# Keys, weights and values of the sample attention in another order inside the MLP, with the value pages on GpSimd's queue

### What does this kernel compute?

```python
def layer_out(x, attn, pool, mods, w_out, norm_mlp, w_up, w_down):
    _, _, g1, sh2, sc2, g2 = mods
    x = x + g1 * (jnp.concatenate([attn, pool], axis=-1) @ w_out)
    h = rms_norm(x, norm_mlp) * (1 + sc2) + sh2
    return x + g2 * (jnp.square(jax.nn.relu(h @ w_up)) @ w_down)

def reference(x_prompt, x_sample, cache_k, cache_v, state_pool, page_table, c_prompt, c_sample, ...):
        mods, q, k, v, u = layer_in(xp, c_prompt, w_ada[l], b_ada[l], norm_mix[l], w_in[l])
        attn = moba_prompt(q, k, v, rel_bias)
        pool = multi_pool(u, 0, w_pool[l], pool_scale[l])
        xp = layer_out(xp, attn, pool, mods, w_out[l], norm_mlp[l], w_up[l], w_down[l])
        ...
        attn = moba_sample(q, k, v, cache_k, cache_v, l, page_table, rel_bias)
        ...
        xs = layer_out(xs, attn, pool, mods, w_out[l], norm_mlp[l], w_up[l], w_down[l])
```

### Which lines change?

In the MLP's steps VectorE turns the next unit of keys ahead of the low halves of weight pieces, in step x = 2 it takes the heads' result earlier, and ScalarE makes the high half of the hidden units ahead of the exponentials. On the sync queue the key pages of a step are issued ahead of the weight pieces. From the MLP on the value pages are issued by GpSimd between its squares, and wait on semaphores of their own (`v_late`). TensorE weighs a unit of values ahead of the MLP's first half of a step, except in step x = 3. The product with the new tokens' values is split into four of 128 columns, one for each quarter of the array.

```diff
@@ -348,6 +349,7 @@
         FD, FP, FC = 3, 5, 12
         WIN_STEPS = 2 * sum(range(1, NG + 1)) + NG * 5
         BANKS = (0, 1, 5, 6)
+        V_LATE = MLP_AT - LAG + 1
 
 
         ADA_FIRST = (2, 3, 0, 1)
@@ -545,6 +547,13 @@
             load_out(1)
             for t in range(END + 1):
                 c, x = (t - MLP_AT) // 8, t % 8
+                if t + 2 < KT_ALL:
+                    if t % 2 == 0:
+                        k_ids = page_ids((t + 2) // UNITS, (t + 2) % UNITS)
+                    load_keys(t + 2, k_ids)
+                if t + 1 < OUT_AT:
+                    load_half(2 * t + 2)
+                    load_half(2 * t + 3)
                 if t == 9:
                     load_part(0)
                     load_part(1)
@@ -563,13 +572,6 @@
                         load_part(8 * c + 7)
                     if x in (4, 5) and c + 1 < N_CH:
                         load_part(8 * c + 8 + x - 4)
-                if t + 2 < KT_ALL:
-                    if t % 2 == 0:
-                        k_ids = page_ids((t + 2) // UNITS, (t + 2) % UNITS)
-                    load_keys(t + 2, k_ids)
-                if t + 1 < OUT_AT:
-                    load_half(2 * t + 2)
-                    load_half(2 * t + 3)
                 if t == KT_ALL + 1:
                     sp.dma_start(nfb, bass.AP(norm_final.tensor, 0, [[0, P], [1, D]])).then_inc(nf_in, 16)
                     sp.wait_ge(kt_ev, QUADS * KT_ALL)
@@ -671,20 +673,40 @@
             pool.dma_start(pool_sample[0, :, STATE - DT:STATE, :], rows_s[1]).then_inc(row_out, 16)
             take_queries(2)
 
-            def squares(c):
-
-                for m in range(HP):
-                    pool.wait_ge(relu_ev, HP * c + m + 1)
-                    pool.tensor_tensor(kT[:, m, :], kT[:, m, :], kT[:, m, :], ALU.mult).then_inc(sqr_ev, 1)
-                    pool.wait_ge(sqr_ev, HP * c + m + 1)
-                    pool.wait_ge(g_high, HP * c + m + 1)
-                    pool.tensor_tensor(g_lo[:, m, :], kT[:, m, :], g_hi[:, m, :], ALU.subtract)\
-                        .then_inc(g_low, 1)
+            def square(c, m):
+
+                pool.wait_ge(relu_ev, HP * c + m + 1)
+                pool.tensor_tensor(kT[:, m, :], kT[:, m, :], kT[:, m, :], ALU.mult).then_inc(sqr_ev, 1)
+                pool.wait_ge(sqr_ev, HP * c + m + 1)
+                pool.wait_ge(g_high, HP * c + m + 1)
+                pool.tensor_tensor(g_lo[:, m, :], kT[:, m, :], g_hi[:, m, :], ALU.subtract).then_inc(g_low, 1)
+
+            v_ids = [None] * (2 * QUADS)
+
+            def read_pages(t):
+                b, u = t // UNITS, t % UNITS
+                _, v_ids[:] = nc.values_load_multi_w_load_instructions(
+                    pages[:, bass.ds(b * PAGES + QUADS * u, 2 * QUADS)], engines=[mybir.EngineType.Pool])
+
+            def values_ahead(t):
+                n = t - LAG + 2
+                if n < KT_ALL:
+                    pool.wait_ge(v_used, n - 1)
+                    if n % 2 == 0:
+                        read_pages(n)
+                    for m in range(QUADS):
+                        pool.dma_start(vring[m::QUADS, n % 2, :, :],
+                                       cv[bass.ds(v_ids[2 * m + n % 2], 1), :, :, :].rearrange("a w q n -> (a w) q n"))\
+                            .then_inc(v_late[n % 2], 16)
 
             take_queries(3)
-            for c in range(N_CH):
-                squares(c)
-                if c + 4 < DB:
+            read_pages(MLP_AT - LAG + 1)
+            for t in range(MLP_AT - 1, END):
+                c, x = (t - MLP_AT) // 8, t % 8
+                if x in (1, 2, 3, 4) and c >= 0:
+                    square(c, x - 1)
+                values_ahead(t)
+                if x == 7 and 4 <= c + 4 < DB:
                     take_queries(c + 4)
 
         @block.scalar
@@ -883,15 +905,13 @@
 
             for t in range(MLP_AT, END):
                 b, c, x = softmax_of(t), (t - MLP_AT) // 8, t % 8
-                if t - LAG + 1 < KT_ALL:
-                    load_values(t - LAG + 1)
                 if x == 0:
                     weights_high(8 * c + 2 if c else 4)
                 if x == 1:
                     relu(c, 0)
+                    hidden_high(c, 0)
                     if b < DB:
                         exps(b)
-                    hidden_high(c, 0)
                     weights_high(8 * c + 3 if c else 5)
                 if x == 2:
                     relu(c, 1)
@@ -1444,14 +1464,14 @@
                 if x == 1:
                     if b < DB:
                         less_max(b)
+                    turn_unit(t + 1)
                     weights_low(8 * c + 3 if c else 5)
-                    turn_unit(t + 1)
                 if x == 2:
                     turn_unit(t + 1)
+                    if 1 <= b <= DB:
+                        own_heads(b - 1)
                     if c:
                         weights_low(8 * c + 4)
-                    if 1 <= b <= DB:
-                        own_heads(b - 1)
                     if b < DB:
                         take_total(b)
                     if c:
@@ -1840,13 +1860,18 @@
                     pe.wait_ge(pT_out, 2 * b + 2)
                     if b:
                         pe.wait_ge(heads_in, b)
-                pe.wait_ge(v_landed[v % 2], 16 * QUADS * (v // 2 + 1))
+                if v < V_LATE:
+                    pe.wait_ge(v_landed[v % 2], 16 * QUADS * (v // 2 + 1))
+                else:
+                    pe.wait_ge(v_late[v % 2], 16 * QUADS * ((v - V_LATE) // 2 + 1))
                 turned = probsT[:, u * P:(u + 1) * P].rearrange("p (r q) -> p q r", q=QUADS)
                 for q in range(QUADS):
-                    last = quarter(4, q, turned[:, q, :], vring[:, v % 2, q, :], u == 0, u == UNITS - 1 and q > 0)
+                    last = quarter(4, q, turned[:, q, :], vring[:, v % 2, q, :], u == 0, False)
                 last.then_inc(v_used, 1)
                 if u == UNITS - 1:
-                    quarter(4, 0, probsT[0:NS, KEYS:], vS, False, True).then_inc(pv, 1)
+                    for q in range(QUADS):
+                        last = quarter(4, q, probsT[0:NS, KEYS:], vS[:, P * q:P * q + P], False, True, P, P * q)
+                    last.then_inc(pv, 1)
 
             def heads(b):
 
@@ -1872,11 +1897,14 @@
                 if t == LAST_STEP:
                     heads(DB - 1)
 
-            def sample_second(t):
-
-                b, x = softmax_of(t), t % 8
+            def sample_weigh(t):
+
                 if 0 <= t - LAG < KT_ALL:
                     weigh_values(t - LAG)
+
+            def sample_total(t):
+
+                b, x = softmax_of(t), t % 8
                 if x == 2 and b < DB:
                     total(b)
 
@@ -2065,12 +2094,13 @@
                     sample_down(i - 1)
                 if i >= 0:
                     sample_up(i)
-                if t % 8 == 4:
-                    sample_second(t)
+                if t % 8 == 3:
                     mlp(t, 0)
+                    sample_weigh(t)
                 else:
+                    sample_weigh(t)
                     mlp(t, 0)
-                    sample_second(t)
+                sample_total(t)
                 if t == TAIL_AT:
                     sample_out()
                 if t == TAIL_AT + 1:
```

More of the change, by code:

```diff
@@ L289, in decoder_step @@
         v_landed = [sem(f"v_landed{i}") for i in range(2)]
+        v_late = [sem(f"v_late{i}") for i in range(2)]
         bias_out, bias_back, row_out, outs, y_out = sems("bias_out bias_back row_out outs y_out")
```

### Where does the old version spend its time?

The page is one execution under the profiler, slowest core; times in us unless marked ns, Lnnn a source line. Parts: engine busy times, 40 slices in busy tenths (PEclk is TensorE's granted clock), DMA queues, the critical chain, the costliest instruction groups (busy, mean ns, idle before and its releaser), DMA issues.

```text
span 984.9 us, 16914 instructions
## 1 busy us (share of the span) xinstructions
PE 902.2 (92%) x6621; PEld 616.8 (63%) x6621; DVE 524.7 (53%) x968; ACT 231.2 (23%) x390; POOL 125.4 (13%) x134
## 2 busy tenths in 40 slices
PE   4699999999899887899899999899899799999896
PEld 3367775555676565666666666666666467675454
DVE  5533314787784766746756766667564232242224
ACT  3242204333220312220320320320220222213102
POOL 0006600000000000210210110110110111202100
PEclk8789999999999889899999999999999799999998
DMA  9902265888688586967977987887875957559992
GB/s 305 345 1 87 86 215 209 303 283 272 191 315 287 174 300 233 348 222 266 370 261 248 376 292 238 353 290 252 335 268 184 351 182 251 180 186 383 398 393 93
DMA packets 133282, 254.25 MB, mean 258 GB/s; under 512 B 10550, under 2 KB 61483, under 8 KB 125003
## 3 DMA queue, kind: packets, MB, share of 16 engines
q1 hardware_dynamic: 95571, 183.54, 53.0%
q10 hardware_dynamic: 36864, 67.13, 19.7%
q0 software_dynamic: 768, 2.51, 0.6%
HBM read 248.57 MB, written 4.75 MB: 257 GB/s over the span
## 4 chain that ended last, share of the span: by engine, by line
PE 70%; DVE 10%; DMA 8%; ACT 3%; issue 3%; ACTq 3%; SPq 1%; POOL 1%; DVEq 0%; POOLq 0%
PE PS L1523 68%; DVE KT L1120 4%; ACTq L849 3%; DMA VR<-in_cache_v_dram 2%; DMA VR<-in_w_up_dram 1%; DMA KR<-in_w_up_dram 1%; DMA KT<-in_w_up_dram 1%; ACT W_split L812 1%; PE PS L1692 1%; DMA W<-in_w_up_dram 1%; DMA X<-in_rel_bias_dram 1%; DMA KR<-in_cache_k_dram 1%; DVE smp L1239 1%; ACT smp L781 1%; PE PS L2098 0%
## 5 line engine op out<-in xcount | busy, mean ns | idle before, releaser
L1523 PE MATMUL PS<-H_split,W_split 128*128 128x512 f32 (+1 forms) x672 | 228.5, 401 | 2.0 <-DVE hT_split L1057 2.0
L1523 PE MATMUL PS<-gT_split,W_split 128*128 128x512 f32 x512 | 172.8, 402 | 3.0 <-POOL kT_split L681 3.0
L1120 DVE STREAM_TRANSPOSE KT<-KR 128x512 f32<-128x512 f32 x256 | 161.3, 680 | 18.7 <-DMA KR<-in_cache_k_dram 18.4
L1523 PEld LDWEIGHTS PS<-H_split,W_split 128*128 128x128 f32 x672 | 128.9, 195 | 50.0 <-issue 25.7
L1523 PE MATMUL PS<-hT_split,W_split 128*128 128x512 f32 (+1 forms) x336 | 131.5, 392 | 0.0
L1523 PEld LDWEIGHTS PS<-gT_split,W_split 128*128 128x128 f32 x512 | 96.1, 188 | 49.6 <-issue 18.7
L1270 DVE TENSOR_TENSOR W_split<-W,W_split 128x1024 fp32r<-128x1024 f32 x64 | 80.9, 1268 | 84.5 <-ACT W_split L812 84.5
L812 ACT ACTIVATE W_split<-W 128x1024 fp32r<-128x1024 f32 x64 | 67.2, 1052 | 230.1 <-DMA W<-in_w_up_dram 132.5
L1523 PE MATMUL PS<-KT,qcur 128*32 128x128 f32 (+1 forms) x2080 | 76.1, 289 | 29.0 <-DVE KT L1120 27.7
L1523 PE MATMUL PS<-kT_split,W_split 128*128 128x512 f32 x256 | 100.3, 392 | 0.0
L1309 DVE SCALAR_TENSOR_TENSOR xT<-PS,mods,xT 128x512 f32<-128x512 f32 x64 | 47.8, 749 | 80.6 <-PE PS L1523 80.6
(11 more groups left out here) (273 smaller groups left out, 963.2 us busy)
## 6 DMA issues: line engine op xcount, KB each, us to landing
KR<-in_cache_k_dram SPq DMA_DIRECT2D x256, 256.0 KB, 4.8
VR<-in_cache_v_dram ACTq DMA_DIRECT2D x256, 256.0 KB, 4.6
W<-in_w_up_dram SPq DMA_DIRECT2D x32, 512.0 KB, 6.7
W<-in_w_down_dram SPq DMA_DIRECT2D x32, 512.0 KB, 6.9
VR<-in_w_ada_dram SPq DMA_DIRECT2D x8, 1024.0 KB, 7.2
smp<-in_w_ada_dram SPq DMA_DIRECT2D x8, 1024.0 KB, 5.9
W<-in_w_in_dram SPq DMA_DIRECT2D x3, 2048.0 KB, 9.0
VR<-in_w_up_dram SPq DMA_DIRECT2D x3, 2048.0 KB, 10.6
```

The costliest lines, as they stand in the source:

```text
L1120: dve.transpose(ktb[:, t % 2, s, :], kring[:, t % 2, s, :]).then_inc(kt_ev, 1)
L1523: return pe.matmul(out, lhsT, rhs, start=start, stop=stop, **kw)
```

### What were the times without the change?

| what | before |
|---|---|
| median of 3 runs | 983.2 us (982.89 to 991.43) |
| the profiled execution's own time | 986.67 us |
| its span in the profile | 984.9 us |
| TensorE matmul busy | 902.2 us (92%) |
| VectorE busy | 524.7 us (53%) |
| ScalarE busy | 231.2 us (23%) |
| GpSimd busy | 125.4 us (13%) |
| chain that ended last | PE 70%, DVE 10%, DMA 8%, ACT 3% |
| granted TensorE clock, mean | 0.958 |

### Faster or slower?

The kernel now needs 3.4% less time.

The changed kernel takes 953.07 us in the median (951.88 to 954.02, 4 runs) against 984.3 us for the kernel before on the same chip: ratio 0.9661, 95% interval 0.9621 to 0.9700, so 31 us faster, or 3.4% by the ratio. The spans of the two profiles are 984.9 and 952.3 us, 32.6 us apart.

A forecast was written before the change was run, and what follows sets the result against it. TensorE was taken to run nearly without a break from the MLP's start, so only its pauses and dropped matmuls could pay. Credits of 20, 5 and 5 us, less 8, gave net 22 of 983 us: 961 us, range 944 to 982.

The forecast's parts named there:

- 20 of the 27.7 us of TensorE's waits for turned keys: TensorE's pauses until VectorE has turned the next keys: 20 of 27.7 us credited, since some lie before the MLP.
- Moving the value issues to GpSimd: ScalarE's issue time goes to mostly idle GpSimd: 0.54 us an issue, four about 2.2 us of a 9 us step.
- The 5 us credited for late value pages: TensorE's waits for value pages that land late, over the whole span: 5 of 6.5 us credited as gain.
- The narrow product: New-key product of each sample, 1.04 us, becomes four side by side: 0.6 us saved in each of 8 samples, 5 us.
- 8 us for late splits and crowded transfers: Taken back: low splits behind 2.48 us of turning, weight pieces behind key issues, transfers crowding as steps shorten; 8 us.
- The prediction's way to a slower kernel: Slow GpSimd issues delay squares; TensorE waits for low halves in each of 8 chunks: about 995 us; slower by over 1%, 0.10.

### Why the prediction came out as it did

The forecast was 961 us with a range of 944 to 982 us; the kernel took 953.07 us, 31 us less than the 984.3 us of the kernel before, where 22 us were forecast. Below, x is the place of a step in its chunk of 8 steps of the MLP.

**The main cause.** The keys of the next step are turned by VectorE ahead of a weight split that waits for ScalarE, so TensorE no longer stands before the key scores. With the splits alone put back ahead of the turning in the changed kernel the time was 971.63 us, so 18.6 of the 31 us went; with the turning alone moved ahead of the splits in the kernel before, it was 968.55 us, 13.6 us less than the kernel before beside it. The prediction credited 20 of the 27.7 us of TensorE's waits for turned keys, and this step held: they fell to 9.1 us. That they fell by 18.6 us too is chance, since a pause cost more than its length and not all of it is this order: 15.6 us of the fall lie behind 400 us, where this order acts, and of the 3.0 us ahead of it the order on the sync queue is the likely part, since with weight pieces ahead of key pages again the whole wait was 12.3 us.

**The missing term: the low clock.** The prediction priced a pause by its own length. In the kernel before, TensorE stood 2.54 us before the scores and was then granted 0.53 and 0.62 of its clock for about 4 us. The step took 11.20 us where the same step, behind a pause of 1.80 us and at a clock of 1.00, took 9.58 us. Over four of the five chunks, where the clock fell so, the step took 7.7 us more than that in all. From 400 to 720 us the mean granted clock rose from 0.97 to 1.00.

**The other missing term: where the value products stand.** The prediction did not price TensorE's new order. With the products right behind the scores the steps x = 5, 6 and 7 went from 7.95 to 7.54 us, a saving of 0.41 us a step: TensorE goes from narrow products back to the full-width ones once and not twice. The Trainium skill, page TensorEngine Tiling (Array Packing), section Key Properties, says that changing the tiling mode drains TensorE; the trace agrees in that one change less saved 0.41 us a step, and in the steps 69 to 73, which have no keys and one such return in either order, both kernels took 6.69 to 6.73 us. That the drain is what the 0.41 us pay for is argued and not shown. With the products put back behind the MLP's first half the kernel took 971.2 us, some 18 us more; nearly half of that (8.2 us) is that GpSimd's issues, and the queries that follow them, wait for these products, so that the scores of a new sample start 2.0 to 2.3 us late.

**Moving the value issues to GpSimd.** It was named as part of what clears the pauses. With the new order on VectorE it is not needed for that: with the values on ScalarE's queue again and all else changed, the wait for turned keys from 400 to 770 us stayed at 1.3 us. With the old order it did not clear them either: with the splits back ahead of the turning, the low split still waited 2.20 us for ScalarE where ScalarE issued nothing, against 2.76 us with the issues, and the wait for keys there was 13.9 us, against 18.9 us with the issues on ScalarE as well. The changed kernel with the values on ScalarE's queue took 955.19 us (948.55 to 961.69), not resolved from 953.07 us. What the queue does is keep value pages on time once steps are short: TensorE waited 9.1 us for them from 400 to 770 us with ScalarE's queue, and no such wait is listed there with GpSimd's. The 5 us credited for late value pages did not show in the list of waits, which went from 6.5 to 6.0 us: a wait of 5.6 us at step 66 went, and one of 3.4 us at step 24 came, for the last pages that ScalarE still issues.

**The narrow product.** Four products of 128 columns side by side take 0.42 us in place of 1.04 for one of 512, 0.6 us in each of 8 samples, as estimated. The step x = 2 shows it: with the value products back behind the first half it takes 8.98 us, against 9.58 us in the kernel before where the clock was full.

**What was given back.** The forecast took back 8 us for late splits and crowded transfers. In the MLP with keys nothing of this size appeared: the chunk fell from 71.6 to 64.4 us, made up of pauses (2.54 and 0.56 us), low clock (1.6 us), the place of the products (four steps, 1.6 us) and the narrow product (0.6 us), 6.9 of 7.2 us. Behind it some came back. The prediction's way to a slower kernel was that a GpSimd issue takes several times 0.54 us and TensorE waits for GpSimd's low halves in every chunk. An issue took 0.555 us, and the wait grew from 3.0 to 9.2 us at one place above all, behind the last keys, in step 68. The timeline of the changed kernel there:

```profile
753.67 1.71 POOL L682 TENSOR_TENSOR kT_split<-kT,gT_split 128x512 fp32r<-128x512 f32 x1 [8.06 <-ACT gT_split L842]
...
755.34 2.21 POOL L698 DMA_DIRECT2D VR<-in_cache_v_dram  x4
...
757.57 1.05 POOL L679 TENSOR_TENSOR kT<-kT 128x512 f32<-128x512 f32 x1
```

and on TensorE:

```profile
755.53 0.49 PE L1543 MATMUL PS<-gT_split,W_split 128*128 128x512 f32 x1 [1.99 <-POOL kT_split L682]
...
760.84 0.77 PE L1543 MATMUL PS<-gT_split,W_split 128*128 128x512 f32 x1 [3.97 <-POOL kT_split L682]
```

GpSimd had waited 8.06 us for ScalarE, issued four pages (2.21 us) between two squares, and TensorE stood 1.99 and 3.97 us; its granted clock was 0.50 from 757.5 to 765 us. Ahead of that ScalarE had waited 7.45 us for a weight piece, at a DMA share of 0.97 to 1.05 from 725 to 755 us. From its value products to the next ones that step took 16.05 us, against 10.78 before. In the same place the kernel with the values on ScalarE's queue took 7.86 us. It came there 12 us later, but that is not the reason: the kernel with the low splits ahead of the turning, its values on GpSimd's queue, came there 18 us later than the changed one and took 16.39 us, and the same kernel with its values on ScalarE's queue took 7.63 us. So the loss goes with the queue; whether by the four issues between two squares or by the weight piece that came late only with GpSimd's queue stays open. The samples' own MLP at the end took 151.9 us against 147.6; the six other kernels told of here took 149.2 to 151.5 us there, and the cause of this was not tried.

**The parts do not add up.** Undone one at a time, VectorE's order cost 18.6 us, the place of the value products 18 us, the order on the sync queue 6 us and the value queue 2 us, the last two not resolved: more than the 31 us in all. A part that is missing lets another part's wait show, as with the queries above. The high half of the hidden units ahead of the exponentials was not tried alone.

### What carries over to other kernels?

On an engine that works in order, put the work that the busiest engine waits for ahead of the work that itself has to wait; three such moves were worth about half of this change. Price a pause of TensorE by the granted clock behind it as well as by its length, and look for it in the time of the next step, since it is not in the list of waits. When a step gets shorter, look at once at the transfers that had been early enough: here the value pages became late on the old queue, and with the new queue the squares were held up at one place.

### What did the runs show of the hardware?

- The granted clock of TensorE fell behind some short pauses and not behind others. In the kernel before it was 0.53 and 0.62 behind 2.54 us, and stayed at 1.00 behind 1.80 us; in the changed kernel with the weight splits back ahead of the turning it was 0.76 and 0.50 behind 2.10 us, and behind another pause of 2.53 us, in a window from 484.8 to 495 us, it stayed at 1.00. Length alone does not decide it in these runs.
- GpSimd issued value pages at 555 ns each with VectorE busy for 56% of the span, against 543 ns for its few issues before, and they landed in 5.1 us in the median, as the 5.0 us of ScalarE's in the same kernel. The Trainium skill, page DMA: Bandwidth & Descriptors, section SWDGE vs HWDGE vs iDMA, says that VectorE, while in its 2-port mode, locks GpSimd out of the memory in which it writes its descriptors; these means show no price of that, and whether VectorE was in that mode beside these issues no run shows.
